# TensorE sums the first thirty-two groups of expert rows one or two points earlier in the second pass

**Trace summary.** How to read it: one execution, slowest core, us unless ns; L and a number is a source line. 1 busy time by engine, 2 the same in 40 slices (tenths; PEclk the granted TensorE clock), 3 DMA queues, 4 the chain that set the end, 5 groups by cost and what they waited for, 6 DMA issues and landing times.

```text
span 1810.9 us, 16579 instructions
## 1 busy us (share of the span) xinstructions
PE 1110.1 (61%) x5557; PEld 544.0 (30%) x5557; DVE 1030.4 (57%) x2682; ACT 272.6 (15%) x656; POOL 1084.8 (60%) x1180
## 2 busy tenths in 40 slices
PE   9977999897778889953333377433333334433355
PEld 8974444365654755620000011100000000000001
DVE  5577756457565684765667865565665444444420
ACT  3422343221210332210000000000000001000000
POOL 5334356555456545666756766666666666666663
PEclk9988999899778879986665578766555566556557
DMA  7887899999998999999989999999999999999997
GB/s 241 327 308 258 324 338 377 365 341 344 402 345 310 366 345 391 411 389 376 382 333 358 390 364 383 366 372 371 366 370 370 367 370 372 380 368 370 370 369 274
DMA packets 178652, 643.92 MB, mean 356 GB/s; under 512 B 21728, under 2 KB 21736, under 8 KB 178440
## 3 DMA queue, kind: packets, MB, share of 16 engines
q0 software_dynamic: 156672, 570.49, 81.7%
q1 hardware_dynamic: 21320, 70.28, 10.8%
q10 hardware_dynamic: 576, 2.10, 0.3%
HBM read 637.24 MB, written 5.16 MB: 355 GB/s over the span
## 4 chain that ended last, share of the span: by engine, by line
PE 32%; DVE 21%; POOL 17%; another core or an unknown queue 14%; issue 12%; DMA 1%; ACT 1%; SPq 0%; DVEq 0%; POOLq 0%; ACTq 0%
PE pp L763 14%; POOL ring L721 8%; DVE ring L1239 6%; PE y L1056 5%; PE pp L773 4%; POOL w_ring L721 2%; POOL act_T L721 2%; DVE w_ring L1239 2%; POOL C_sample L721 2%; PE pp L842 2%; DVE act_T L1239 2%; DVE C_sample L1239 1%; POOL keys_T L721 1%; PE pp L1013 1%
## 5 line engine op out<-in xcount | busy, mean ns | idle before, releaser
L721 POOL DMA_INDIRECT ring<-in_u_experts,expert_idx x316 | 304.5, 964 | 281.1 <-issue 79.0
L721 POOL DMA_INDIRECT ring<-in_v_experts,expert_idx_by_token x342 | 329.3, 963 | 219.9 <-remote 90.5
L1239 DVE SCALAR_TENSOR_TENSOR ring<-ring,x_normed 128x1024 f32<-128x1024 f32 x316 | 372.9, 1215 | 134.3 <-DMA ring<-in_u_experts,expert_idx 105.5
L1056 PE MATMUL a<-ring,z_columns 128*32 128x512 f32 x660 | 213.3, 956 | 178.9 <-DMA ring<-in_v_experts,expert_idx_by_token 106.6
L763 PE MATMUL pp<-act_T,w_ring 128*128 128x128 f32 (+2 forms) x1216 | 281.7, 393 | 12.7 <-ACT act_T L1920 4.8
L1056 PE MATMUL y<-ring,z_columns 128*32 128x512 f32 x792 | 229.8, 772 | 77.5 <-DMA ring<-in_v_experts,expert_idx_by_token 49.3
L763 PEld LDWEIGHTS pp<-act_T,w_ring 128*128 128x128 f32 x1216 | 191.4, 203 | 103.4 <-issue 94.4
L1056 PE MATMUL a<-w_ring,z_columns 128*32 128x512 f32 x124 | 77.3, 967 | 78.1 <-DMA ring<-in_v_experts,expert_idx_by_token 48.6
L773 PE MATMUL pp<-w_ring,act_T 128*128 128x128 f32 (+1 forms) x832 | 111.1, 294 | 22.0 <-issue 10.7
L1056 PEld LDWEIGHTS a<-ring,z_columns 128*32 128x32 f32 x660 | 36.8, 146 | 271.6 <-issue 270.8
L773 PEld LDWEIGHTS pp<-w_ring,act_T 128*128 128x128 f32 (+1 forms) x832 | 103.6, 189 | 35.5 <-issue 33.4
(11 more groups left out here) (355 smaller groups left out, 1802.5 us busy)
## 6 DMA issues: line engine op xcount, KB each, us to landing
w_ring<-in_w_all SPq DMA_DIRECT2D x100, 512.0 KB
ring<-in_w_all SPq DMA_DIRECT2D x12, 512.0 KB, 9.6
ring<-in_v_experts,expert_idx_by_token POOLq DMA_INDIRECT x342
ring<-in_u_experts,expert_idx POOLq DMA_INDIRECT x316
x_res<-in_x_prompt SPq DMA_DIRECT2D x4, 512.0 KB, 15.7
C_sample<-in_state_C SPq DMA_DIRECT2D x4, 512.0 KB
out_C_s<-C_sample ACTq DMA_DIRECT2D x4, 512.0 KB
out_y_p<-x_res SPq DMA_DIRECT2D x16, 128.0 KB
```

The costliest lines, as they stand in the source:

```text
L721: pool.indirect_dma_start(out=slot[s], out_offset=None, in_=a["u_experts"] if kind == "u" else a["v_experts"], in_offset=bass.IndirectOffs ...
L1056: ins = pe.matmul(total[low:low + 32, half * 512:(half + 1) * 512], zcols[:, part % 2, lo:lo + 32], rhs, start=False, stop=True, skip_grou ...
L1239: dve.scalar_tensor_tensor(out=slot[s], in0=slot[s], scalar=1.0, in1=xn_now[:, :], op0=ALU.mult, op1=ALU.mult, accum_out=dots[:, part % 4, ...
```

**Timings so far.**

| what | before |
|---|---|
| time, median of 3 runs | 1606.88 us (1605.38 to 1608.33) |
| span of the profiled execution | 1810.9 us |
| TensorE matmul busy | 1110.1 us, 61% of the span |
| VectorE busy | 1030.4 us, 57% |
| GpSimd busy | 1084.8 us, 60% |
| DMA | 643.92 MB, mean 356 GB/s; 9 tenths busy in nearly every slice |
| queue of the indirect gathers | 570.49 MB, 81.7% of the 16 DMA engines' span |
| GpSimd idle until a group was summed into y, 200 to 620 us | 86.2 us in 18 waits |
| TensorE idle until rows of v had landed, 200 to 620 us | 2.1 us in 1 wait |

**Task.**

```python
q = (xt @ w_query).reshape(blk, PEER_HEADS, PEER_KEY_DIM)
s1 = jnp.einsum('nhd,hkd->nhk', q[..., :PEER_HALF], k1)
s2 = jnp.einsum('nhd,hkd->nhk', q[..., PEER_HALF:], k2)
...                                    # top 16 of the sums of the two halves
u_sel = u_tab[experts]
act = jax.nn.gelu(jnp.einsum('nd,nhkd->nhk', xt, u_sel), approximate=False)
z = (gate * act)
out = jnp.einsum('nhk,nhkd->nd', z, v_tab[experts])
```

**Patch.** Only the table `PE_BY` changes. It gives, for each of the 224 points of TensorE's stream, the number of groups that must be summed when the point has been passed. Groups 1 to 3 stand two points ahead of where they stood, groups 4 to 32 one point ahead, groups 33 to 41 where they were. The 32 groups are all of tile 1's rows of v. Nothing else in the program is altered, and the order of the gathers is the same.

```diff
 PE_BY = [0, 0, ...
-    0, 0, 0, 0, 0, 0, 0, 0, 0, 0, 0, 0, 0, 0, 0, 0, 0, 1, 1, 2, 2, 3, 4, 4, 5, 5, 6, 6, 7, 7, 8, 8, 8, 9, 10, 10,
-    11, 11, 12, 12, 13, 13, 13, 14, 14, 14, 15, 15, 15, 15, 16, 17, 17, 17, 17, 18, 18, 18, 18, 18, 18, 18, 18, 19,
-    19, 19, 19, 19, 19, 19, 19, 19, 20, 20, 20, 20, 20, 20, 20, 20, 21, 22, 23, 23, 24, 24, 24, 24, 25, 26, 26, 27,
-    28, 30, 32, 32, 32, 32, 32, 32, 32, 32, 32, 32, 32, 32, 32, 32, 32, 32, 32, 32, 32, 32, 32, 32, 32, 32, 33, 33,
+    0, 0, 0, 0, 0, 0, 0, 0, 0, 0, 0, 0, 0, 0, 0, 1, 1, 2, 2, 3, 3, 4, 4, 5, 5, 6, 6, 7, 7, 8, 8, 8, 9, 10, 10,
+    11, 11, 12, 12, 13, 13, 13, 14, 14, 14, 15, 15, 15, 15, 16, 17, 17, 17, 17, 18, 18, 18, 18, 18, 18, 18, 18,
+    19, 19, 19, 19, 19, 19, 19, 19, 19, 20, 20, 20, 20, 20, 20, 20, 20, 21, 22, 23, 23, 24, 24, 24, 24, 25, 26,
+    26, 27, 28, 30, 32, 32, 32, 32, 32, 32, 32, 32, 32, 32, 32, 32, 32, 32, 32, 32, 32, 32, 32, 32, 32, 32, 32,
+    32, 32, 33, 33, 33, 33, 34, 34, 34, 35, 35, 36, 36, 36, 36, 37, 37, 37, 37, 38, 38, 38, 38, 39, 39, 39, 39,
```

More of the change, by code:

```diff
@@ L231 @@
     175, 175, 178, 179, 182, 182, 186, 186, 190, 190, 194, 194, 198, 198, 201, 202, 653]
-PE_BY = [0, 0, 0, 0, 0, 0, 0, 0, 0, 0, 0, 0, 0, 0, 0, 0, 0, 0, 0, 0, 0, 0, 0, 0, 0, 0, 0, 0, 0, 0, 0, 0, 0, 0, 0, 0, 0,
[7 rows of a table removed]
+PE_BY = [0, 0, 0, 0, 0, 0, 0, 0, 0, 0, 0, 0, 0, 0, 0, 0, 0, 0, 0, 0, 0, 0, 0, 0, 0, 0, 0, 0, 0, 0, 0, 0, 0, 0, 0, 0, 0, 0,
[7 rows of a table added]
 ACT_STEPS = ("g5 f1 g4 f1 g1 f1 g4 f1 g3")
```

**Forecast.** It took TensorE and DMA as both near their limit in the second pass, gathers alone after about 790 us. The 6.8 us of filled DMA, scaled to 6 and lowered to 5 us, gave 1602 us, range 1593 to 1610.

**Effect.** The edit cost 1.2% of the run time.

The changed kernel takes 1625.53 us (median of 4 runs, 1624.38 to 1627.57) against 1606.13 us for the kernel before: ratio 1.0119, 95% interval 1.0103 to 1.0134, so 19.4 us slower.

A forecast was written before the change was run, and what follows sets the result against it.

The forecast's parts named there:

- The empty DMA ahead of the first group: Before TensorE sums group 1: slots of v come free some 11 us earlier, filling 6.8 us of empty DMA.
- These 6.8 us would survive nearly whole: To the kernel's end: TensorE's pass itself moves ahead, so 6.8 us scale to 6 us of time, lowered to 5 us.
- a chain of dot products that wait for landings of u: In TensorE's pass: dot products wait for landings of u, one for 9.18 us, and these come earlier.
- The later waits get shorter by about a chunk: After the first group: waits shrink by about one chunk each, but DMA is nearly full there, so little can be won.
- The strongest way to a slower kernel: Second pass: TensorE reaches groups before rows land; 1 us stall in about ten groups, about 1617 us; slower by over 0.2%: 0.19.

The follow-up runs named there:

- second profile: The kernel before, unchanged, profiled again because its first profiled execution had a span of 1810.9 us; span 1608.8 us.
- run 471: Not a run of the study: GpSimd has executed 471 instructions when the pass ends, in the kernel before as in the changed one.
- a shorter lead: The kernel before with u gathered up to 40 picks ahead of v and not 44, table unchanged: 1677.48 us, ratio 1.0445.

**Why the prediction was wrong.**

The main cause of the loss: TensorE reaches groups 10 to 32 before their rows of v have landed and stands still inside the second pass. Its idle time for landings grows from 5.8 us to 27.4 us, the pass ends 16.0 us later, and the kernel takes 19.4 us longer.

- **The empty DMA ahead of the first group would be filled (6.8 us of it): right.** GpSimd's idle time before that group falls from 16.65 us (second profile of the kernel before) to 5.34 us, and in the two stretches of 10 us there the DMA share rises from 0.62 and 0.71 to 1.02 and 1.03.
- **These 6.8 us would survive nearly whole, 5 us of the time: over-sized.** With only the first nine groups ahead the kernel took 1604.95 us, ratio 0.9986 (0.9973 to 0.9999) to the kernel before, 1 to 2 us. The 5 us rested on a chain of dot products that wait for landings of u, one of them for 9.18 us. That reading does not hold: the row names no u (its releaser is "another core or an unknown queue"), and what VectorE began after that wait, at 480.77 us of the first trace, is a copy of a result of TensorE out of `pp` (line 1433), which in the second profile waits for TensorE (4.8 us). So the row most likely showed VectorE behind TensorE's pass. With nine groups ahead VectorE's waits for u fell from 95.7 to 62.4 us, and the pass ended only 3.6 us sooner: in this stretch it is mostly TensorE that sets the pace (busy 100.00 of the 100 us from 200 us on before, 99.89 there).
- **The later waits get shorter by about a chunk, with little to win and, by the sum, nothing to lose: this is the step that failed.** GpSimd's waits for y did fall, from 45.3 to 27.8 us. But the sum put the cost of stalls at nothing, as if rows had landed when TensorE came a point earlier; the first trace showed one landing wait, of 2.1 us. In a second profile of the same kernel, whose span of 1608.8 us is near the timed runs, TensorE already came up to 1.7 us ahead of the landing at seven groups. One point earlier it stalled ten times, up to 6.24 us each, and eight of these stalls are at groups where it had not waited before. With only groups 10 to 32 ahead the kernel took 1625.78 us, the whole loss.
- **The strongest way to a slower kernel, a stall of 1 us in about ten groups and 1617 us: the right mechanism and the right number of groups, with a stall of 2.7 us on average (27.4/10) in place of 1 us.** The forecast gave a slower kernel a chance of 0.19.

That time lost by TensorE inside the pass costs the kernel time was shown by holding TensorE in the kernel before with 25 useless matmuls at six of these groups: 1623.06 us against 1608.05 us, the pass 12.9 us later, with 1.8 us of landing waits. GpSimd's waits grew there for other slots than in the changed kernel: for v, which TensorE frees, from 45.3 to 59.2 us, while those for u, which VectorE frees, stayed at 47.4 us. How the loss reaches the end is shown by seven profiles, of the two kernels and of five variants: whatever ends the pass later or earlier, from 688.5 to 755.3 us, the rest takes 913 to 920 us. GpSimd has run 471 instructions when the pass ends, in the kernel before (second profile) as in the changed one, so the same gathers are left, and the DMA engines then move 397 to 420 GB/s in every slice of the changed kernel but the last. In the pass a late TensorE makes VectorE late: VectorE's waits for TensorE grow from 42.6 to 101.9 us. VectorE's slots of u then come back late: GpSimd's waits for them grow from 47.4 to 78.9 us, and the DMA moves 8.7 MB less between 300 and 700 us. These last links, from TensorE by VectorE to GpSimd, are read from the two traces and were not isolated by a run of their own.

The 21.6 us of added stalls became 16.0 us of pass. Up to the end of the pass TensorE's idle time, whatever it waited for, rises from 49.6 to 63.6 us, by 14.0 us, since other waits shrink; the largest that goes is one of 5.6 us at line 856 (the decay columns of a tile's mixer). Its busy time rises by 1.9 us, from 642.2 to 644.1 us, and the two together are 15.9 of the 16.0 us. So the lower granted clock (0.85 before and 0.81 after, both as means from 400 to 500 us) is not the cause: slower matmuls would stand in the busy time.

The Trainium skill, "DMA: Bandwidth & Descriptors", section Anatomy of one DMA, gives about 2 us plus the bytes at 436 GB/s for a DMA of GpSimd's queue, an estimate of 3.2 us for 512 KB. Here it took longer: gathers of v took 10.0 us in the median between 200 and 520 us in the second profile of the kernel before, from issue to landing, with other gathers in flight, and the measured time is the one to plan with. The same page, section Issuing engines are not separate DMA queues, says that transfers from all issuing engines interleave on the same 16 DMA engines; the trace agrees in that the weights of the pass, 12 transfers of 512 KB from SyncE between 300 and 400 us in the second profile of the kernel before, share the 419 GB/s there with the gathers.

**What to carry to other kernels.**

In a fixed instruction stream a consumer has two wrong places: too late, and the producer waits for its slot (138.6 us of such waits with a shorter lead, 1677 us); too early, and the engine stands still with other work behind it (27.4 us, 1625 us). Before a consumer is moved ahead, read how long its data had been there when it came, at every place it stands and in a profile whose span matches the timed runs. Where it already waits for the landing, as at seven groups here, there is nothing to move; where it does not, the move must be shorter than the time that the data had been there, which eight of the ten stalls show. A late engine was priced here by one mark, the end of the phase that it paces: what came after took 913 to 920 us in all seven profiles. In the two kernels the producer's waits for slots of every kind, added up, say the same: GpSimd won 17.5 us on one kind, lost 31.5 us on another, and ended 15.3 us behind, with a span 15.6 us longer.

**What the runs showed of the hardware that was not expected.**

Indirect gathers of 512 KB, 128 rows of 4 KB each, kept the DMA at 418 to 420 GB/s for over 600 us on end, in the kernel before (second profile) and in the changed one. The time of a gather from issue to landing, by its median over the run for v into the ring's slots, was 12.4 us in the first and 10.6 us in the second, at the same 643.92 MB of traffic; so it is to be read for each kernel and stage.
